# Separate accumulator banks for projection halves, and a new order of weight loads in a convolution stage

**Profiler page.** How to read it: one execution, slowest core, us unless ns; L and a number is a source line. 1 busy time by engine, 2 the same in 40 slices (tenths; PEclk the granted TensorE clock), 3 DMA queues, 4 the chain that set the end, 5 groups by cost and what they waited for, 6 DMA issues and landing times.

```text
span 1485.8 us, 24804 instructions
## 1 busy us (share of the span) xinstructions
PE 1408.1 (95%) x9395; PEld 1181.7 (80%) x9395; DVE 1084.8 (73%) x1656; ACT 772.1 (52%) x1142; POOL 5.5 (0%) x6
## 2 busy tenths in 40 slices
PE   6998899999989999999998899999999999999998
PEld 2864688999766579999797556899998777799997
DVE  6997469888945559989955485776666968676666
ACT  4234655555552555555564675555546432465454
POOL 0000000000000000000001000000000000000000
PEclk9999999999999999999999999999999999999999
DMA  9739248888788839888625102455464433355551
GB/s 368 273 127 381 99 181 337 326 314 305 289 314 328 312 131 367 350 333 331 250 86 159 55 1 87 138 192 197 169 233 135 171 114 114 114 199 175 196 194 56
DMA packets 58218, 315.69 MB, mean 212 GB/s; under 512 B 7043, under 2 KB 8620, under 8 KB 34080
## 3 DMA queue, kind: packets, MB, share of 16 engines
q1 hardware_dynamic: 54194, 304.35, 55.4%
q10 hardware_dynamic: 3950, 10.31, 2.2%
HBM read 311.85 MB, written 1.15 MB: 211 GB/s over the span
## 4 chain that ended last, share of the span: by engine, by line
PE 70%; DVE 13%; ACT 6%; issue 5%; DMA 4%; SPq 0%; ACTq 0%; DVEq 0%
PE bank L2261 58%; PE bank L2535 2%; DVE w_lo L1381 2%; ACT w_hi L760 2%; DMA raw<-in_stream 1%; DMA arena<-in_mod_pe 1%; PE bank L2134 1%; PE bank L2619 1%; DVE arena L1409 1%; DVE hf L1537 1%; PE bank L2211 1%; ACT hf L800 1%; DMA arena<-in_mod_later 1%; DVE x L1543 1%; ACT hf L1298 1%
## 5 line engine op out<-in xcount | busy, mean ns | idle before, releaser
L1381 DVE TENSOR_TENSOR w_lo<-raw,w_hi 128x2048 fp32r<-128x2048 f32 x178 | 407.3, 2289 | 165.0 <-ACT w_hi L760 164.1
L2261 PE MATMUL bank<-h_hi,w_hi 128*128 128x256 f32 x1704 | 488.2, 287 | 2.7 <-ACT arena L1242 0.9
L2261 PE MATMUL bank<-h_lo,w_hi 128*128 128x256 f32 x1704 | 482.5, 283 | 0.0
L2261 PE MATMUL bank<-h_hi,w_lo 128*128 128x256 f32 x1704 | 482.4, 283 | 0.0
L760 ACT ACTIVATE w_hi<-raw 128x2048 fp32r<-128x2048 f32 x178 | 340.6, 1914 | 120.4 <-PE bank L2261 110.2
L2261 PEld LDWEIGHTS bank<-h_hi,w_hi 128*128 128x128 f32 x1704 | 327.5, 192 | 10.3 <-issue 4.2
L2261 PEld LDWEIGHTS bank<-h_lo,w_hi 128*128 128x128 f32 x1704 | 327.4, 192 | 2.3 <-issue 0.7
L2261 PEld LDWEIGHTS bank<-h_hi,w_lo 128*128 128x128 f32 x1704 | 327.2, 192 | 0.0
L1784 DVE SCALAR_TENSOR_TENSOR arena<-bank,par,arena 128x255 f32<-128x255 f32 (+1 forms) x264 | 109.1, 476 | 111.6 <-ACT arena L1030 79.2
L2261 PE MATMUL bank<-w_hi,a_hi 128*128 128x512 f32 x368 | 145.3, 395 | 5.3 <-DVE a_lo L1809 4.2
L2261 PE MATMUL bank<-w_hi,a_lo 128*128 128x512 f32 x368 | 143.6, 390 | 0.0
(11 more groups left out here) (331 smaller groups left out, 1718.7 us busy)
## 6 DMA issues: line engine op xcount, KB each, us to landing
raw<-in_stream SPq DMA_DIRECT2D x186, 1024.0 KB, 5.0
arena<-in_mod_stream SPq DMA_DIRECT2D x64, 768.0 KB, 7.5
arena<-in_mod_later SPq DMA_DIRECT2D x48, 512.0 KB, 8.2
early_pieces<-in_mod_pe SPq DMA_DIRECT2D x32, 512.0 KB, 8.0
arena<-in_mod_pe SPq DMA_DIRECT2D x8, 512.0 KB, 9.8
raw<-in_mod_pe SPq DMA_DIRECT2D x8, 512.0 KB, 10.8
sq<-row_store ACTq DMA_DIRECT2D x7, 512.0 KB, 3.8
sq<-in_bias SPq DMA_DIRECT2D x8, 256.0 KB, 6.4
```

The source lines that it names most:

```text
L1381: nc.vector.tensor_tensor(w_lo[s][:], raw[s][:], w_hi[s][:].bitcast(F32), ALU.subtract).then_inc(lo_done, 1)
L2261: ins = nc.tensor.matmul(out_, l, r, start=first and n == 0, stop=last and n == 2, **kw)
```

**Old kernel.**

| what | value |
|---|---|
| median of 3 runs | 1489.86 us (1486.02 to 1490.99) |
| profiled execution, its own time | 1487.94 us |
| its span | 1485.8 us |
| mean granted TensorE clock | 0.987 |
| TensorE busy | 1408.1 us, 95% of the span |
| VectorE busy | 1084.8 us, 73% |
| ScalarE busy | 772.1 us, 52% |
| chain that ended last: share of TensorE | 70% |
| DMA share of the conv stage, 438 to 446 us | 1.01 |
| granted TensorE clock, 442 to 446 / 446 to 450 / 454 to 458 us | 0.99 / 0.50 / 1.00 |

**Reference program.**

```python
y = jnp.concatenate([y_ssm, y_att], axis=-1) @ ab_w_out[i]       # "ab_out"

def conformer_conv(h, w_in, b_in, dw_w, dw_b, ln_g, ln_b, w_out, b_out):
    a = h @ w_in + b_in                                          # "cm_in"
    a = a[..., :D_CONV] * jax.nn.sigmoid(a[..., D_CONV:])
    a = causal_dwconv(a, dw_w, dw_b)
    a = jax.nn.silu(layer_norm(a, ln_g, ln_b))
    return a @ w_out + b_out                                     # "cm_out"
...
x = x + g1 * (ox @ mla_w_o[j])                                   # "mla_out"
...
def hyena_mixer(u, w_in, b_in, conv_w, conv_b, ...):
    z = dwconv3(u @ w_in + b_in, conv_w, conv_b)
    x1, x2, v = jnp.split(z, 3, axis=-1)
    h_fwd, h_bwd = hyena_filters(...)
    v = v * x2
    y = (two_sided_fftconv(v, h_fwd, h_bwd) + v * d_bias) * x1   # inverse transform: "hy_y"
    return y @ w_out + b_out                                     # "hy_out"
...
mod_x = silu_c @ mod_w[i] + mod_b[i]                             # weights of the "later" pieces
```

**Patch.** A table now gives each half of a projection its banks. The second halves of `cm_out` and `mla_out` sum in banks 0 and 1; `hy_out` sums its first half in banks 0 and 1 and its second in 4 and 5; `ab_out` keeps 4 and 5 for both. A second table says which count of `bank_free` a half waits for, and `None` means no such wait. The four parts of `hy_y` use banks 5, 4, 6 and 7, and only the first two still wait for a bank. In the conv stage pieces 8 to 11 are now queued ahead of chunk 6 of `cm_in` and pieces 12 to 15 ahead of chunk 7. Six matmuls of zeros are put between the second and the third transform of the filter taps.

```diff
--- before.py
+++ after.py
@@ -520,6 +520,10 @@
                         ("hy_out", 4)):
             FILL[name] = _f
             _f += n
+
+        HY_Y_BANK = (5, 4, 6, 7)
+        OUT_BANKS = {"ab_out": ((4, 5), (4, 5)), "cm_out": ((4, 5), (0, 1)), "mla_out": ((4, 5), (0, 1)), "hy_out": ((0, 1), (4, 5))}
+        OUT_FREE = {"ab_out": (FILL["ab_out"], FILL["ab_out"] + 2), "cm_out": (FILL["cm_out"], None), "mla_out": (FILL["mla_out"], None), "hy_out": (None, FILL["hy_y"] + 2)}
 
         def ffn_columns(f):
 
@@ -689,10 +693,10 @@
             load_later(5, 8)
             load_plain("cm_in", 3, 6)
             sp.dma_start(conv_inv[0:BINS + 1], A["conv_inv"].rearrange("p (a b) -> p a b", a=4)).then_inc(sem("inverse_landed"), 16)
+            load_later(8, 12)
             load_plain("cm_in", 6, 7)
-            load_later(8, 12)
+            load_later(12, 16)
             load_plain("cm_in", 7)
-            load_later(12, 16)
             load_plain("cm_out", 0, 1)
             load_later(16, 24)
             load_plain("cm_out", 1, 2)
@@ -1749,7 +1753,7 @@
                         dve.wait_ge(sem("out_half"), gate + fh + 1)
                     else:
                         dve.wait_ge(chunk_done, Q[name] + 2 * fh + 2)
-                    x_add(j, X_VERSION[n], t, fh, bank[4 + fill % 2], gate, fill + 1)
+                    x_add(j, X_VERSION[n], t, fh, bank[OUT_BANKS[name][fh][t]], gate, fill + 1)
                     if j == 1:
                         lo_upto(Q[name] + 4)
                         lo_upto(Q[name] + 5)
@@ -2111,7 +2115,7 @@
                     k = 2 * c + e
                     c0 = COL["hy_d_bias_2"] + k
                     ins = nc.vector.scalar_tensor_tensor(z_c[:, DT + k, :], z_c[:, 2 * DT + k, :], par[:, c0:c0 + 1],
-                                                         half(4 + fill % 2, e), ALU.mult, ALU.add)
+                                                         half(HY_Y_BANK[c], e), ALU.mult, ALU.add)
                 ins.then_inc(bank_free, 1)
                 dve.wait_ge(bank_free, fill + 1)
                 k = 2 * c
@@ -2235,16 +2239,15 @@
                 for c in range(4):
                     q, (fh, kh) = Q[name] + c, divmod(c, 2)
                     chunk_ready(q)
-                    fills = [FILL[name] + 2 * fh + t for t in range(2)]
-                    if kh == 0:
-                        for fill in fills:
-                            pe.wait_ge(bank_free, fill - 1)
+                    sums = OUT_BANKS[name][fh]
+                    if kh == 0 and OUT_FREE[name][fh] is not None:
+                        pe.wait_ge(bank_free, OUT_FREE[name][fh])
                     places = [(k, t) for t in range(2) for k in range(4)] if kh else [(k, t) for k in range(4) for t in range(2)]
                     for k, t in places:
                         if fh == 0 and t == 0 and k % 2 == 0:
                             pe.wait_ge(staged[0], staged[1][2 * kh + k // 2])
                         tok, i = slice(t * P, (t + 1) * P), order[4 * kh + k]
-                        ins = three(bank[4 + fills[t] % 2][:], w_at(q, k, 4, 0, HALF_D), (h_hi[:, i, tok], h_lo[:, i, tok]),
+                        ins = three(bank[sums[t]][:], w_at(q, k, 4, 0, HALF_D), (h_hi[:, i, tok], h_lo[:, i, tok]),
                                     kh == 0 and k == 0, kh == 1 and k == 3, swap=True)
                         if kh and t == 0 and k == 3:
                             ins.then_inc(sem("out_half"), 1)
@@ -2621,8 +2624,10 @@
                     ins.then_inc(sem("later_used"), 1)
 
             pe.wait_ge(sem("cm_landed"), 64)
-            for i in range(3):
+            for i in range(2):
                 taps_turn(i)
+            stay_awake(6, FILTER_BANK[2])
+            taps_turn(2)
             x_turn(2, 1, 3)
             taps_turn(3)
             pe.wait_ge(sem("both_ready"), 1)
@@ -2806,12 +2811,13 @@
             for c in range(4):
                 fill = FILL["hy_y"] + c
                 pe.wait_ge(sem("product"), c // 2 + 1)
-                pe.wait_ge(bank_free, fill - 1)
+                if c < 2:
+                    pe.wait_ge(bank_free, fill - 1)
                 for e in range(2):
                     k = 2 * c + e
                     for part, y in enumerate((y_re, y_im)):
                         for ft in range(2):
-                            ins = nc.tensor.matmul(half(4 + fill % 2, e), y[:, ft, k * P:(k + 1) * P], idft[:, part, ft, :],
+                            ins = nc.tensor.matmul(half(HY_Y_BANK[c], e), y[:, ft, k * P:(k + 1) * P], idft[:, part, ft, :],
                                                    start=(part + ft == 0), stop=(part + ft == 2))
                 ins.then_inc(sem("hy_y_done"), 1)
             projection("hy_out", part_of("hy_out"))
```

**After the run.** Change in run time: -0.79%.

| what | before | after |
|---|---|---|
| median | 1489.07 us (4 runs) | 1476.91 us (4 runs, 1474.3 to 1477.9) |
| ratio to before | | 0.9921, 95% interval 0.9902 to 0.9940 |
| profiled execution, its own time | 1487.94 us | 1476.69 us |
| its span | 1485.8 us | 1474.1 us |

The kernel became faster by 0.8%, about 12 us; the forecast was 1480.5 us, with a range of 1476 to 1486 us.

The account below looks back on a forecast made before the run. TensorE, busy 95% of the span, was taken to bound the kernel. Conv loads 5 us, projection halves 2 us, inverse transform and Hyena projection about 2.5 us: about 9.5 us in sum, giving 1480.5 us, range 1476 to 1486.

Parts of the forecast that it names:

- The conv stage, forecast 5 us: Conv stage: pieces 12 to 15 queued about 6 us earlier, last landing some 4.5 us earlier; with clock kept up, 5 us.
- the pause in the queue: Conv stage: SyncE queue idle from 422.6 us until chunk 6's load, which waits for its slot; pieces 8 to 11 go there.
- the place of pieces 12 to 15: Conv stage: these pieces, queued only from 433.9 us before, go right behind chunk 6, about 6 us earlier.
- The banks, forecast 4.5 us: Projection halves of MLA and Hyena gain 2 us; inverse transform and Hyena projection about 2.5 us together.
- Two halves at 1.0 us: MLA and Hyena projections: waits of about 1.0 us each for VectorE's read of a bank go, 2 us.
- the transform at 1.3: Inverse transform: loses its wait of 1.3 us.
- the start of the Hyena projection at 1.2: Hyena projection: loses its wait of 1.2 us.
- the conv projection would gain nothing: Projection cm_out: has no wait for a bank to lose, since later pieces fill its break.
- The zero matmuls, "cost nothing": Zero matmuls between tap transforms: fall into a wait of TensorE and cost nothing.
- The feared loss: Conv stage: chunks 6 and 7 land too late, split and next chunk wait, time becomes 1494 us; slower given 0.03.

**Why the prediction was right.**

**The main cause.** The gain of 12 us (ratio 0.9921, 0.9902 to 0.9940) is waits of TensorE taken out in two places that are worth about the same, and at the first of them the half clock that followed the waits. In the conv stage, pieces of 512 KB that TensorE waited for now leave the DMA queue ahead of a 1 MB chunk whose split began only 4.3 us after it had landed: 16.64 us from the first of eight pieces to the block transforms became 11.18 us. In the Hyena stage and the MLA projection, banks of their own take out the waits for VectorE's read: 39.87 us became 35.62 us, and 25.12 us became 23.86 us from MLA's last value product to the first matmul behind its projection. By the stretches the two places are worth 5.46 and 5.51 us. The 1.2 us that are left are not put down to anything; they lie within the interval, 8.9 to 14.6 us. With the loads changed alone the kernel's ratio was 0.9968 (0.9947 to 0.9989), with the banks changed alone 0.9957 (0.9939 to 0.9974).

**The conv stage, forecast 5 us: right in the mechanism, and near in the sum partly by luck.** The step was that pieces 12 to 15, queued 6 us earlier, would land 4.5 us earlier and that TensorE, keeping its clock, would win 0.5 us more. They were queued 6.0 us earlier and the last one landed 6.2 us earlier, counted from the first turn of x (TensorE's first transposes in that stage). The eight pieces took 3.59 us from their start to the next instruction instead of 9.38, which is 5.79 us, and the chunk behind them, no longer partly at half clock, gave 1.05 us more. Of these 6.84 us, 3.64 us had been idle time; the other 3.20 us had gone mostly to the half clock behind it, which the forecast had priced at 0.5 us. A new wait of 1.38 us, for a product of VectorE that stands behind a late bias row, took part of that back: 5.79 + 1.05 - 1.38 = 5.46 us. The forecast had not seen that wait; its sum came near because it had also priced the landing and the clock too low.

**One half of the reason given inside that step carries nothing by itself.** It spoke of the pause in the queue, which pieces 8 to 11 would use, and of the place of pieces 12 to 15. With pieces 8 to 11 alone moved into the pause the last piece ended 43.4 us after the first turn of x, against 43.2 us in a run with the old order (the clock fell to half ahead of the pieces in both traces), and the ratio was 1.0017 (0.9999 to 1.0035). Only with pieces 12 to 15 ahead of the 1 MB chunk as well did the wait go. Whether these alone would do is not known.

**The banks, forecast 4.5 us: right, and a little too low.** Two halves at 1.0 us, the transform at 1.3 and the start of the Hyena projection at 1.2 were read from the waits. The stretches gave 4.25 + 1.26 = 5.51 us, where the idle time of the same four waits was 4.49 us: here TensorE lost about a quarter of a microsecond more at each restart than the wait itself shows. That the conv projection would gain nothing was right too, since it had no such wait.

**The zero matmuls, "cost nothing": right, but not all.** They cost 0.16 us (4.28 instead of 4.12 us from the first tap transform to the first turn of x). In three of the five traces of kernels without them TensorE's clock fell to half, 1.2 GHz, between about 406 and 416 us, right around the wait of 1.3 us that the zeros fill, and the way to the later pieces was 4.0 to 4.2 us longer; in none of the three traces with them did it fall. With the zeros alone the kernel's ratio was 0.9987 (0.9973 to 1.0001). That they hold the clock up is not shown: three drops placed at random among the eight traces fall on the five without zeros in 10 of 56 ways, a chance of 0.18.

**The feared loss did not come.** The fear was that chunks 6 and 7 of the projection, behind 2 MB of pieces each, would land too late, so that the split and the next chunk wait. They went out as before but landed 3.9 and 4.5 us later. ScalarE's split of them still began 4.0 and 4.3 us after the landing, since it waited for TensorE, and TensorE waited for no weight chunk there.

**What to carry to other kernels.**

Where a load waits in the queue for a slot to come free, look at what stands behind it, and put what is needed first ahead of it; then look at what stands ahead of the transfer that is waited for, since filling a pause alone may bring nothing. Give the second half of a projection banks of its own where free ones exist, and price it by the start-to-start time of the instructions around the wait, which is more than the idle time in the list. Before a term of a few microseconds is read from two traces, measure it between the same two instructions in both: here 3.9 us of the difference of the spans came about before the first changed instruction.

**What the hardware showed that was not expected.**

The granted clock falls at different places in executions of the same instructions. The kernel before fell to 0.52 between 142 and 146 us, the kernel after stayed at 1.00 there and fell at 500 us, where the instructions ahead had the same waits (0.89, 0.42 and 1.66 us) in both. None of the other seven traces fell at 142 us. At 500 us the second trace of the whole change fell too (0.84 and 0.73 from 500 to 508 us), at a cost of 1.5 us in both, and none of the six other traces did, so that drop may come of the change; no run tells. The first tap transform, ahead of every changed instruction, started between 401.8 and 405.8 us in the eight traces. That is not much less than either part of the change is worth. It may be a reason why 31 runs of the kernel before lie between 1483.2 and 1496.9 us; that was not shown.

Between 406 and 416 us the clock fell around a single wait of 1.3 us in three traces. TensorE had been busy for 7.97 of the 8 us ahead of 406 us in the one with the banks alone. The drop cost 4 us on the way to the later pieces. The kernel before had the same wait (1.32 us) at full clock, so the wait alone does not decide it.
